# Sample attention of the second layer: half of the value pages fetched by ScalarE's queue

### Which function is being tuned?

```python
def dsa_attend(q, k_sel, v_sel, valid):
    B, Q = q.shape[:2]
    qg = q.reshape(B, Q, N_KV_DSA, N_HEADS_DSA // N_KV_DSA, HEAD_DIM)
    s = jnp.einsum('bqgrd,bqkgd->bqgrk', qg, k_sel).astype(jnp.float32) * (HEAD_DIM ** -0.5)
    p = jax.nn.softmax(jnp.where(valid[:, :, None, None, :], s, -jnp.inf), axis=-1)
    o = jnp.einsum('bqgrk,bqkgd->bqgrd', p.astype(v_sel.dtype), v_sel)
    return o.reshape(B, Q, N_HEADS_DSA * HEAD_DIM)

    # layer1_sample, one batch: keys and values come through the page table pt
    def one(args):
        pt, q_b, k_b, v_b, qi_b, wi_b, ki_b = args
        ...
        page = pt[ip // PAGE_SIZE]
        off = ip % PAGE_SIZE
        inew = jnp.clip(ix - past, 0, T - 1)
        k_s = jnp.where(from_past, cache_k[page, off], k_b[inew])
        v_s = jnp.where(from_past, cache_v[page, off], v_b[inew])
        return dsa_attend(q_b[None], k_s[None], v_s[None], valid)[0]
```

### What was edited?

SyncE issues only the value pages 0 to 3 of each batch. ScalarE reads the page numbers of pages 4 to 7 into its own registers and issues these four loads itself, for batches 0 and 1 at the start of the stage and for batch b+1 right after the copy of batch b's probabilities. The slots, the semaphores and their counts stay the same. SyncE still reads all 8 page numbers of a batch.

```diff
@@ selected_attention, block.sync @@
             def load_v(b, pages):
                 if b >= 2:
                     sp.wait_ge(S["weighed"], b - 1)
-                for j in range(N_PAGES):
+                for j in range(N_PAGES // 2):
                     sp.dma_start(vslot[:, b % 2, j, :], cache_v[ds(pages[j], 1), :, :].rearrange("a k d -> (a k) d"))\
                       .then_inc(v_in[b % 2][j // 4], 16)
@@ selected_attention, block.scalar @@
-            for b in range(2):
-                kt_out(act, b, 0)
-                kt_out(act, b, 2)
+            def load_v(b):
+                if b >= 2:
+                    act.wait_ge(S["weighed"], b - 1)
+                at = b * N_PAGES + N_PAGES // 2
+                pages = nc.values_load_multi_w_load_instructions(
+                    K.pages[0:1, at:at + 4], [mybir.EngineType.Activation], min_val=0, max_val=cache_v.shape[0] - 1)[1]
+                for n, pid in enumerate(pages):
+                    act.dma_start(vslot[:, b % 2, N_PAGES // 2 + n, :],
+                                  cache_v[ds(pid, 1), :, :].rearrange("a k d -> (a k) d")).then_inc(v_in[b % 2][1], 16)
+
+            kt_out(act, 0, 0)
+            kt_out(act, 0, 2)
+            load_v(0)
+            kt_out(act, 1, 0)
+            kt_out(act, 1, 2)
             for x in range(3):
                 exp(0, x)
+            load_v(1)
             for b in range(B):
                 if b + 2 < B:
                     kt_out(act, b + 2, 0)
                 probs_out(b)
+                if 2 <= b + 1 < B:
+                    load_v(b + 1)
                 if b + 1 < B:
                     exp(b + 1, 0)
                 if b + 2 < B:
```

### What did one profiled run look like?

How to read it: one execution, slowest core, us unless ns; L and a number is a source line. 1 busy time by engine, 2 the same in 40 slices (tenths; PEclk the granted TensorE clock), 3 DMA queues, 4 the chain that set the end, 5 groups by cost and what they waited for, 6 DMA issues and landing times. The chain is left out here.

```text
span 1900.4 us, 30660 instructions
## 1 busy us (share of the span) xinstructions
PE 1712.8 (90%) x11694; PEld 1414.6 (74%) x11694; DVE 862.1 (45%) x1680; ACT 606.6 (32%) x1267; POOL 124.5 (7%) x166
## 2 busy tenths in 40 slices
PE   5998897888898999999997786787888999999998
PEld 4787565555488998899986574454467999889987
DVE  4447536555443322233226988984545233223322
ACT  3325465233223321122214344553323222112220
POOL 1223003100000000000000022110000000000000
PEclk9999899999898999999998898887998999999999
DMA  5232311999622222333321121102652231233221
GB/s 182 67 117 84 109 48 41 343 390 391 233 67 67 69 86 78 97 94 89 103 67 46 47 67 42 29 1 80 195 143 59 76 88 62 83 89 88 70 80 67
DMA packets 177021, 201.31 MB, mean 106 GB/s; under 512 B 21650, under 2 KB 131538, under 8 KB 176914
## 3 DMA queue, kind: packets, MB, share of 16 engines
q1 hardware_dynamic: 172242, 193.58, 31.9%
q10 hardware_dynamic: 4592, 6.05, 0.9%
q0 software_dynamic: 80, 0.26, 0.1%
HBM read 190.77 MB, written 9.08 MB: 105 GB/s over the span
## 5 line engine op out<-in xcount | busy, mean ns | idle before, releaser
L209 PE MATMUL ps<-feat_lo,w_hi 128*128 128x288 f32 x1408 | 417.6, 297 | 7.4 <-PEq L2139 3.9
L211 PE MATMUL ps<-feat_hi,w_hi 128*128 128x288 f32 x1408 | 417.5, 296 | 0.0
L210 PE MATMUL ps<-feat_hi,w_lo 128*128 128x288 f32 x1408 | 417.1, 296 | 0.0
L191 DVE TENSOR_TENSOR w_lo<-w_raw,w_hi 128x2048 fp32r<-128x2048 f32 x96 | 220.1, 2293 | 348.4 <-ACT w_hi L185 348.1
L185 ACT ACTIVATE w_hi<-w_raw 128x2048 fp32r<-128x2048 f32 x96 | 183.5, 1912 | 354.3 <-PE ps L217 349.9
L209 PEld LDWEIGHTS ps<-feat_lo,w_hi 128*128 128x128 f32 x1408 | 266.6, 189 | 8.6 <-issue 4.4
L210 PEld LDWEIGHTS ps<-feat_hi,w_lo 128*128 128x128 f32 x1408 | 266.7, 189 | 0.0
L211 PEld LDWEIGHTS ps<-feat_hi,w_hi 128*128 128x128 f32 x1408 | 266.5, 189 | 0.0
L2239 DVE TENSOR_TENSOR f_prod<-f_silu,ps 128x576 f32<-128x576 f32 x44 | 33.2, 755 | 363.2 <-ACT f_silu L2218 363.2
L209 PE MATMUL ps<-w_lo,feat_hi 128*128 128x512 f32 (+1 forms) x448 | 181.7, 405 | 12.6 <-DVE feat_lo L2091 5.5
L210 PE MATMUL ps<-w_hi,feat_lo 128*128 128x512 f32 (+1 forms) x448 | 177.6, 396 | 0.0
(11 more groups left out here) (331 smaller groups left out, 2358.8 us busy)
## 6 DMA issues: line engine op xcount, KB each, us to landing
s_vslot<-in_cache_l_v_dram SPq DMA_DIRECT2D x64, 512.0 KB, 7.9
s_kslot<-in_cache_l_k_dram SPq DMA_DIRECT2D x56, 512.0 KB, 9.3
w_raw<-in_w_gate_dram SPq DMA_DIRECT2D x44, 512.0 KB, 3.9
w_raw<-in_w_up_dram SPq DMA_DIRECT2D x44, 512.0 KB, 5.2
w_raw<-in_w_in_dram SPq DMA_DIRECT2D x18, 1024.0 KB, 5.2
w_raw<-in_w_down_dram SPq DMA_DIRECT2D x16, 1024.0 KB, 5.0
s_vslot<-in_cache_l_v_dram SPq DMA_DIRECT2D x64, 128.0 KB, 2.4
s_kslot<-in_cache_l_k_dram SPq DMA_DIRECT2D x56, 128.0 KB, 2.3
```

Of the source, the lines that this page charges most:

```text
L191: dve.tensor_tensor(self.K.w_lo[:, n % 2, :], self.K.w_raw[:, n % 2, :], self.K.w_hi[:, n % 2, :].bitcast(F32), ALU.subtract).then_inc(sel ...
L209: pe.matmul(out, lhs[0], rhs[1], start=start, stop=False)
L210: pe.matmul(out, lhs[1], rhs[0], start=False, stop=False)
L211: return pe.matmul(out, lhs[0], rhs[0], start=False, stop=stop)
```

### What were the times without the change?

| what | value |
|---|---|
| time, median of 3 runs | 1905.23 us (1904.95 to 1905.6) |
| profiled execution: its time, and the span of its records | 1902.61 us, 1900.4 us |
| TensorE matmul busy over the span | 1712.8 us (90%) |
| VectorE, ScalarE busy over the span | 862.1 us (45%), 606.6 us (32%) |
| granted TensorE clock, mean | 0.954 |
| the stage of the change, in the trace | about 1305 to 1400 us |
| in it, 1310 to 1320: TensorE busy, DMA share | 8.40 us of 10, 0.60 |
| in it, 1360 to 1370: TensorE busy, DMA share | 7.18 us of 10, 0.66 |

### Did it help?

New time over old: 0.9962, so close to no change.

The changed kernel takes 1896.16 us (median of 5 runs, 1894.5 to 1898.36), beside 1905.23 us of the kernel before. The ratio is 0.9962 with a 95% interval of 0.995 to 0.9973: 9.1 us less. The prediction said 1896.3 us. Its profiled execution took 1895.68 us with a span of 1893.5 us.

The account below looks back on a forecast made before the run. The prediction took SyncE, issuing every key and value page, to pace the second layer's sample attention. Its terms, -11.1 + 1 + 1.2 = -8.9 us, gave 1896.3 us from 1905.2, range 1892.5 to 1901.5.

Parts of the forecast that it names:

- SyncE's saving: Second layer's sample attention: four value issues, 1.85 us, leave each SyncE round; over six rounds 11.1 us.
- ScalarE's part: Second layer's sample attention: ScalarE reads and issues four pages; costs 1 us over the stage, 1.2 us at its end.
- the late exponential: Stage end, where no key load paces the work: ScalarE's last exponential comes about 1.2 us late.
- a late key copy: Each batch: key copy ends near 1356.2, second score group waits; TensorE loses 0.3 to 0.8 us, mostly hidden.
- ScalarE's page numbers and issues: Between probabilities' copy and next exponential: four page numbers 1.45 us, four issues 1.85 us, about 3.3 us together.
- The sum of -8.9 us: Whole kernel: -11.1 + 1 + 1.2 = -8.9 us, from 1905.2 to 1896.3 us.
- The way to the other side: ScalarE's loads take over 5 us, key copies delay scores 2 us or more: about 1907 us; slower given 0.06.

### Why the prediction came out right, and where its terms were off

**The main cause.** The kernel became 9.1 us faster (1905.23 to 1896.16) because SyncE, whose instructions pace this stage, has fewer of them in each round. TensorE waits for the keys of the batch after the next, and SyncE issues them only when it has read eight page numbers (2.88 us in every round but one of both kernels) and issued the values of the batch before. The value issues of the six rounds that lie ahead of the last keys fell from 23.26 to 10.87 us, and the stage from 94.80 to 85.45 us. Two runs carry this. With SyncE kept busy for the freed time by reading five unused page numbers a round, and ScalarE still fetching half of the value pages, the kernel took 1903.84 us, not to be told from the kernel before (ratio 1.0005, 0.999 to 1.002), with the same bytes moved over the same two queues as in the changed kernel. With SyncE's four issues taken out and ScalarE fetching nothing, so that half of the values were left out, it took 1894.91 us (ratio 0.9946, 0.9926 to 0.9965). A second queue as such gives nothing that can be measured here; the shorter instruction stream of the first one gives the gain. The Trainium skill has the rule in DMA: Bandwidth & Descriptors, section "Issuing engines are not separate DMA queues": starting DMAs from several engines saves only the sequencer's time for starting them, "which is usually small relative to the DMA itself". The run with SyncE's time put back agrees. One issue is short beside its transfer here too (0.33 us, and a median of 2.4 us to landing), but four of them with their register work are 1.8 to 1.9 us of a round of 11 us, and SyncE's round is what is waited for.

**SyncE's saving, said to be 6 x 1.85 = 11.1 us: right mechanism, 0.5 us too much in the rounds, and one gain unforeseen.** It is seen alone in the kernel in which SyncE issued four values and ScalarE fetched nothing. There the six rounds fell by 10.6 us (66.03 to 55.42). In the changed kernel they fell by 9.78: the value issues gave 12.39 us, since two rounds of value issues had been about 1 us longer together than the others before, the key issues took 2.26 us back (27.07 instead of 24.81 us), whose time the prediction took to stay, and the rest took 0.35. The tail behind the last round, where the sum had no term for SyncE's part, fell by 0.9 us too with SyncE's part alone. In the kernel before TensorE ran about 3.4 us of it at 1.2 GHz instead of 2.4 (granted clock 0.55 over 1382.4 to 1386.2 us), shortly after 2.29 us of standing for keys, and one group of four matmuls took 1.07 us instead of 0.60; in both kernels with the shorter rounds the clock was 1.00 there. No run tried the clock by itself. It can't be the cause of the six rounds' gain, since SyncE waits for nobody in them.

**What the added key issue time is.** In four of the changed kernel's six rounds one key issue took 0.95 to 1.28 us where 0.33 us is usual, and one of 0.93 us stood in the last key load. This needs no load of ScalarE: with SyncE's part alone there were such issues of 0.41 to 1.11 us. It needs no shorter round either: with SyncE issuing all eight values and ScalarE fetching four pages besides, three key issues took 0.77 to 1.31 us in rounds of 11.4 to 11.6 us, and one in the last key load 0.69 us. With the round brought back to 10.8 us by the unused page numbers there was none over 0.6 us, although ScalarE fetched its pages. What does go with every long one is a packet on a DMA queue that the profile calls "instruction": all 27 issues of over 0.6 us in the six kernels ran beside such a packet, as only 50 of the other 565 did. In the kernel before, four of these packets, one a round, started in SyncE's 2.88 us of reading page numbers; in the shorter rounds they met the key issues.

**ScalarE's part, said to cost 1 us over the stage and 1.2 us at its end.** The total was right and its make-up partly wrong. Against the kernel with SyncE's part alone the stage of the changed kernel is 2.1 us longer, 0.8 us in the six rounds and 1.3 us in the tail, in one profiled execution of each; the times of the two kernels do not tell them apart (ratios of 0.9926 to 0.9965 and 0.995 to 0.9973). At the very end, where no key load paces the work, the late exponential cost 0.6 us and not 1.2: TensorE turned the last probabilities 1.98 us behind the product before them, instead of 1.35. About 0.35 us more came from the exponentials of the batch before, which kept VectorE waiting for their sum, and 0.3 us lie ahead of that. The 0.8 us lie in SyncE's key issues, which took 27.07 us with ScalarE's loads and 26.14 without, a sum that moves with the long issues, and not in scores that wait for a late key copy, as the prediction had it: TensorE computes them in two groups, and the second needs a key copy that ScalarE makes behind its loads. The prediction had taken 3.3 us for ScalarE's page numbers and issues. They took 2.85 in five of six batches: the copy of the probabilities and the next exponential start 3.34 or 3.35 us apart instead of 0.50, as four page numbers cost it about 0.8 us and not half of SyncE's 2.9. So the key copy ended at 1353.12, and the second score group began at 1353.20, 1.31 us after the first one's start, which is the distance it has before too (1354.55 to 1355.87). In the remaining batch two of ScalarE's issues took 0.50 and 0.63 us, the two starts lay 4.08 us apart, and TensorE lost 0.7 us before its second score group. The prediction counted such a loss of 0.3 to 0.8 us in every batch, most of it hidden; it came once.

**The number was closer than its parts.** The sum of -8.9 us met 9.1 us measured (9.35 in the profiled stage) because its errors stood against each other: the rounds gave 0.5 us less than forecast with SyncE's part alone, the tail 0.9 us that was not forecast, and ScalarE's cost of 2.2 us came out at 2.1 from other places. That is luck in part.

**The way to the other side did not come.** The prediction's rival was that ScalarE needs over 5 us for its loads, so that late key copies hold back the scores and the kernel takes about 1907 us. It was busy with them for 2.85 us, and once for 3.6. A kernel in which ScalarE did its part and SyncE saved nothing, with pages 4 to 7 fetched a second time into a spare buffer, took 1908.9 us, ratio 1.0026 (1.001 to 1.0041).

**What is left open.** Moving ScalarE's loads ahead of its first key copy of the round made the exponential prompt and gave 1898.3 us, no better than the changed kernel; its profiled stage was 3.5 us longer (88.98 against 85.45). ScalarE's issues then ran beside SyncE's key issues (5.63 us for eight in one round), which may be the reason, but is not separated from the long issues that come without ScalarE. What holds an issue up beside an "instruction" packet was not tried either. Whether the whole kernel was slower can't be told either, since the intervals overlap (0.9957 to 0.9987, and 0.995 to 0.9973).

### What carries over to other kernels?

Where an engine that only issues DMAs paces a stage, count its instructions and its silences too: here eight page numbers cost as much as six issues (2.88 us, and 0.46 to 0.52 us from one issue to the next). Moving issues to another engine pays by what leaves the pacing engine's round. It costs the delay of the new engine's critical work where nothing hides that, here above all at the end of the stage. A shorter round also shifts which work runs side by side, so price the neighbouring instructions with a margin.

### What was not expected of the hardware?

SyncE's issue of one 128 KB page takes 332 or 333 ns for most key pages and 332 to 382 ns for most value pages, but some take two to six times as long, and they are not spread evenly. In the two main kernels and the four experiments 27 of SyncE's 592 key and value issues in this stage took over 600 ns. All 27 overlapped in time with a packet of 16 KB or 8 KB on a queue of the kind "instruction" (q8, q14); of the other 565 issues 50 did. The packets of 16 KB come about once a round, and most start close to the scores, so 25 of the 27 also began in the short stretches in which TensorE computes scores (those hold 176 of the 592). In the changed kernel, from the instructions of line 1730 in the stretch 1352.80 to 1352.85, while the scores ran from 1351.89 on:

```profile
L1730 SPq DMA_DIRECT2D s_kslot<-in_cache_l_k_dram x1: 992/992/992, 1352.8 to 1352.8; - x1
```

The DMA queues in 1352.27 to 1353.90 of the same kernel, which holds this issue (columns: packets, MB, share of the 16 engines):

```profile
q8 instruction: 1, 0.02, 4.8%
q14 instruction: 1, 0.01, 1.5%
```

In 1344.6 to 1352.2, where none of SyncE's nine issues took over 400 ns, the same view has no line of that kind. Before the change four of these 16 KB packets (at 1343.8, 1355.4, 1365.5 and 1376.0) started while SyncE read page numbers, and so did four in the kernel with SyncE's time put back (1343.7, 1355.1, 1365.1 and 1376.4). In the changed kernel five fell into key loads (1335.9, 1343.3, 1352.4, 1362.3 and 1371.1), and it has 6 issues of over 600 ns instead of 3. The two go together in every case, but no run moved a packet by itself, so what holds the issue up is not shown. One of the two long issues outside the scores fell together with two issues of ScalarE, in the kernel with ScalarE's part alone:

```profile
1327.71 1.80 SPq L1731 DMA_DIRECT2D s_kslot<-in_cache_l_k_dram  x3
...
1328.00 1.01 ACTq L1893 DMA_DIRECT2D w_raw<-in_cache_l_v_dram  x2
```

SyncE's issue took 772 ns and ScalarE's second one about 510 instead of 339. The Trainium skill, Perfetto Trace Analysis, section "DMA Instruction — HWDGE (DVE, Sync)", says that a sequencer locks the shared block that generates descriptors for its exclusive use, and that the wait for this lock is part of the instruction's recorded time. This trace agrees at this place in that both got longer where they met, though two "instruction" packets ran there as well. Elsewhere the two engines hardly hold each other up: of ScalarE's 48 issues that overlapped with one of SyncE's pages, 42 took 339 to 378 ns, beside 339 alone. With ScalarE's loads moved to the head of the round, two of them took 339 and 347 ns wholly within SyncE's issue of 2.02 us. So between these two engines a wait for that lock does not explain SyncE's long issues, least of all those that came when ScalarE issued nothing.
